# Reordering page turns, spT copies and mixed chunks in the attention stage of a hybrid decoder layer

### Which function is being tuned?

```python
xp, xs = rms_norm(hp, attn_norm), rms_norm(hs, attn_norm)
qp, kp, vp = project_qkv(xp, ...); qs, ks_, vs = project_qkv(xs, ...)
k_all = concatenate([gather_past(cache_k, page_table), ks_], axis=1)      # the same for v_all
c_p = cumsum(log_sigmoid(xp @ w_fgate + b_fgate), axis=1)                 # c_s: with the cached gates
mix_p = fox_attention(qp, kp, vp, c_p, c_p, 0, 128)                       # 16 heads, 4 key heads
mix_s = fox_attention(qs, k_all, v_all, c_s[:, past_len:], c_s, past_len, 4)
# fox_attention: softmax(q.k / sqrt(128) + c[t] - c[s], causal) @ v
hp = hp + mix_p @ w_o; hs = hs + mix_s @ w_o
hp = hp + square(relu(rms_norm(hp, mlp_norm) @ w_up)) @ w_down            # the same for hs
```

### Which lines change?

Five places are edited. PAGE_SLOT is no lower than 3, so that VectorE's first three page transposes (and the loads tied to these slots) come in slot 3 instead of 1 and 2. SyncE issues the load of gate row 1 behind the 16 loads of pages of sequence 0 instead of ahead of them. On ScalarE take_spT stands at the end of its slot, behind take_pT, s_exps and exps, instead of first. On TensorE turn_sprob moves from the end of slot lag 3 to slot lag 4, behind scores(u), and the mixed chunks move from ahead of values(u-5) to the end of the slot.

```diff
--- before.py
+++ after.py
@@ -42,7 +42,7 @@
     NU = NH * QT
     NPS = 5
     TURN_LAG, VALUE_LAG = 4, 5
-    PAGE_SLOT = [1 + n * 13 // 16 for n in range(NB * NPG)]
+    PAGE_SLOT = [max(3, 1 + n * 13 // 16) for n in range(NB * NPG)]
     LATE = NU - 2 * QT
     SEQ_SLOT = [PAGE_SLOT[NPG * b + NPG - 1] + 1 for b in range(NB)]
     assert PAGE == P and HD == P and SEQ == 4 * P and HALF * 4 <= 2048 and NPG == 8 and KC == 2 * UC
@@ -601,12 +601,12 @@
             sp.wait_ge(pages_loaded, 16)
             ahead = page_numbers(sp, 0)
             sp.wait_ge(unit_used, U_V + 2 * NKV - 1)
-            load_c_row(1)
             for p in range(NPG):
                 load_k_page(0, p, ahead[p])
             for p in range(NPG):
                 load_v_page(0, p, ahead[p])
             sp.wait_ge(kv_turned, 1)
+            load_c_row(1)
             load_c_row(2)
 
 
@@ -1068,8 +1068,6 @@
             take_kv(2)
             take_kv(4)
             for u in range(NU + VALUE_LAG):
-                for b in seq_at(u, 4):
-                    take_spT(b)
                 if u >= TURN_LAG and u - TURN_LAG < NU:
                     take_pT(u - TURN_LAG)
                 for b in seq_at(u, 2):
@@ -1082,6 +1080,8 @@
                     act.wait_ge(kv_dve, 2)
                     act.wait_ge(cdiag_made, 1)
                     nc.scalar.copy(late_v, v_tok[:, :, (NKV - 1) * P:NKV * P]).then_inc(kv_act, 1)
+                for b in seq_at(u, 4):
+                    take_spT(b)
                 if u >= VALUE_LAG and (u - VALUE_LAG) % 2:
                     take_out((u - VALUE_LAG) // 2)
                 for k in range(2):
@@ -2380,6 +2380,8 @@
             for u in range(NU + VALUE_LAG):
                 if u < NU:
                     scores(u)
+                for b in seq_at(u, 4):
+                    turn_sprob(b)
                 if u < 3:
                     for n in range(5 + 2 * u, min(7 + 2 * u, 10)):
                         turn_kv(n)
@@ -2387,17 +2389,15 @@
                     turn_out(b)
                 if u >= TURN_LAG and u - TURN_LAG < NU:
                     turn_probs(u - TURN_LAG)
-                for c in range(KC - 1):
-                    if MIXED_SLOT[c] + 2 == u:
-                        mixed_chunk(c)
                 if u >= VALUE_LAG:
                     values(u - VALUE_LAG)
                 for b in seq_at(u, 0):
                     score_seq(b)
-                for b in seq_at(u, 3):
-                    turn_sprob(b)
                 for b in seq_at(u, 4):
                     s_values(b)
+                for c in range(KC - 1):
+                    if MIXED_SLOT[c] + 2 == u:
+                        mixed_chunk(c)
 
             def last_chunks(c):
```

### What does the profiler show before the change?

One profiled execution on the slowest core, in us unless ns is written; L12 is line 12 of the kernel. 1 busy time (PEld: TensorE's weight loads), 2 busy tenths in 40 slices (PEclk: granted clock), 3 DMA queues, 4 the chain that ended last, 5 costly groups with the idle time before them and its releaser, 6 DMA issues.

```text
span 2112.6 us, 44600 instructions
## 1 busy us (share of the span) xinstructions
PE 2067.7 (98%) x17411; PEld 2012.1 (95%) x17411; DVE 1584.3 (75%) x2505; ACT 1016.4 (48%) x1935; POOL 307.4 (15%) x491
## 2 busy tenths in 40 slices
PE   9999999998999999999999999999999999999999
PEld 7999997677999899999999999989999999999999
DVE  6766655555333898888888888899888887888876
ACT  6333324446332555555555555565555554555554
POOL 2410003444010421111111111110000000000000
PEclk9999999999999999999999999999999999999999
DMA  6333337773323244545454545495555545554553
GB/s 190 97 83 90 94 94 239 262 250 122 90 82 88 68 132 133 158 132 159 129 162 128 164 126 165 124 282 156 149 144 147 147 138 148 143 146 135 164 171 107
DMA packets 437469, 303.21 MB, mean 144 GB/s; under 512 B 17651, under 2 KB 407509, under 8 KB 437061
## 3 DMA queue, kind: packets, MB, share of 16 engines
q1 hardware_dynamic: 424100, 268.68, 45.0%
q0 software_dynamic: 13168, 32.53, 4.6%
q10 hardware_dynamic: 48, 0.02, 0.0%
HBM read 261.32 MB, written 39.85 MB: 143 GB/s over the span
## 4 chain that ended last, share of the span: by engine, by line
PE 85%; DVE 6%; DMA 3%; issue 3%; ACT 2%; POOL 0%; SPq 0%; DVEq 0%; ACTq 0%
PE ps L2438 10%; PE ps L2436 10%; PE ps L2439 10%; PE ps L2498 8%; PE ps L2500 8%; PE ps L2499 8%; PE ps L2103 7%; PE ps L2104 7%; PE ps L2107 7%; DMA d_raw<-u_rows 3%; PE ps L2332 2%; PE ps L2283 2%; PE ps L2310 1%; DVE w_lo L1917 1%; PE ps L2352 1%
## 5 line engine op out<-in xcount | busy, mean ns | idle before, releaser
L2498 PE MATMUL ps<-d_fac,w_hi 128*128 128x272 f32 x1792 | 523.3, 292 | 9.8 <-DVE w_lo L1917 4.8
L2500 PE MATMUL ps<-d_fac,w_lo 128*128 128x272 f32 x1792 | 518.1, 289 | 0.0
L2499 PE MATMUL ps<-d_fac,w_hi 128*128 128x272 f32 x1792 | 516.4, 288 | 0.0
L2103 PE MATMUL ps<-act_lo,w_hi 128*128 128x272 f32 x1280 | 348.0, 290 | 5.0 <-DVE act_lo L1668 5.0
L2498 PEld LDWEIGHTS ps<-d_fac,w_hi 128*128 128x128 f32 x1792 | 337.2, 188 | 15.2 <-issue 11.9
L2104 PE MATMUL ps<-act_hi,w_hi 128*128 128x272 f32 x1280 | 345.2, 289 | 0.0
L2499 PEld LDWEIGHTS ps<-d_fac,w_hi 128*128 128x128 f32 x1792 | 337.7, 188 | 0.0
L2500 PEld LDWEIGHTS ps<-d_fac,w_lo 128*128 128x128 f32 x1792 | 337.1, 188 | 0.0
L2107 PE MATMUL ps<-act_hi,w_lo 128*128 128x272 f32 x1280 | 265.1, 288 | 0.0
L2103 PEld LDWEIGHTS ps<-act_lo,w_hi 128*128 128x128 f32 x1280 | 240.8, 188 | 8.7 <-issue 4.6
L2104 PEld LDWEIGHTS ps<-act_hi,w_hi 128*128 128x128 f32 x1280 | 241.1, 188 | 0.0
(11 more groups left out here) (302 smaller groups left out, 4382.5 us busy)
## 6 DMA issues: line engine op xcount, KB each, us to landing
w_raw<-in_w_up SPq DMA_DIRECT2D x128, 512.0 KB, 6.3
w_raw<-in_w_down SPq DMA_DIRECT2D x100, 512.0 KB, 4.9
w_raw<-in_w_qkv SPq DMA_DIRECT2D x48, 512.0 KB, 3.7
u_rows<-t_buf POOLq DMA_DIRECT2D x128, 136.0 KB, 2.1
d_raw<-u_rows SPq DMA_DIRECT2D x31, 544.0 KB, 4.1
v_page<-in_cache_v SPq DMA_DIRECT2D x64, 256.0 KB, 5.7
w_raw<-in_w_o SPq DMA_DIRECT2D x32, 512.0 KB, 3.9
d_raw<-u_rows SPq DMA_DIRECT2D x31, 408.0 KB, 5.6
```

Of the source, the lines that this page charges most:

```text
L2103: pe.matmul(out[:, a, :], wh, l[:, cols], start=start, stop=False)
L2498: pe.matmul(out, wh[:, c % 4], lo, start=start and c == 0, stop=False, skip_group_check=not start)
L2499: pe.matmul(out, wh[:, c % 4], hi, start=False, stop=False, skip_group_check=not start)
L2500: ins = pe.matmul(out, wl[:, c % 4], hi, start=False, stop=c == UC - 1, skip_group_check=not start)
```

### How fast was the old version?

| | before |
|---|---|
| median of 3 | 2112.79 us (2111.51 to 2114.22) |
| profiled execution, time / span | 2114.22 / 2112.6 us |
| PE busy | 2067.7 us (98%) |
| DVE / ACT / POOL busy | 1584.3 / 1016.4 / 307.4 us |
| chain that ended last | PE 85%, DVE 6%, DMA 3%, issue 3%, ACT 2% |
| stretch 325 to 520 us | PE busy 176.2 of 195 us |

### Faster or slower?

The edit cost 0.92% of the run time.

The changed kernel took 2132.43 us (median of 4, 2130.05 to 2134.62) beside 2113.24 us of the kernel before: ratio 1.0092, 95% interval 1.0074 to 1.0109, slower by 19 us. The profiled execution of it took 2135.82 us with a span of 2134.2 us, a little more than the timed ones.

What follows compares the result with a forecast made beforehand. TensorE was taken as the attention stage's bound, with short gaps waiting for ScalarE or VectorE. Terms +9 (copies) +2 (gate row) -2 (mixed chunks) = +9 us, taken as +6.5: 2119 us, range 2109 to 2126.

Steps and rivals of the forecast that it cites:

- The term for the copies: Attention stage: take_spT behind take_pT and exps delays s_values, 1.1 us for each of eight sequences, 9 us lost.
- The wide cycle: Cycle at 416 to 421 us: pT 0.61 and exps 0.97 us come before spT, s_values starts 1.5 us later.
- The sum was then cut from 9 to 6.5 us: Face value +9 us taken as +6.5, as ScalarE's and VectorE's work done ahead may shorten later waits.
- The late turn of sprob hides the wait for the exponentials: Attention stage: turning sprob behind the next scores hides most of the 4.6 us ahead of its eight turns.
- the strongest way to the other side: exps and pT finish during sprob's turn, spT wait doesn't grow; 4.6 + 2 us back less 2: 2108 us; chance of faster 0.2.
- The late gate row: Start of attention: row 1 lands at about 342, first normalisation ends near 344 instead of 338; 2 us stay lost.
- The mixed chunks behind the values: Attention stage: moved behind the values, they hide about 2 us of the 5.0 us waits for act_lo.

### Why was the prediction wrong?

The main cause of the 19.2 us is the place of the spT copies in ScalarE's program. With this one edit undone, the changed kernel took 2116.9 us, and with this one edit alone the kernel before rose from 2112.1 to 2125.9 us. TensorE's wait for these copies, once for each of eight sequences, is 18.3 us instead of 2.9 us. The second cause is the gate row queued behind 16 page loads, 3.6 us in the trace. The forecast had both mechanisms and the direction, but 2119 us, at most 2126, was far too little. The term for the copies was 9 us, and that edit alone measured 13.8 to 14.4 us.

- **The spT copies wait behind the copy of the turned probabilities (take_pT) and the exponentials (exps): right, but mis-sized, and this is the step that failed.** The forecast read 1.5 us from one cycle and then took 1.1 us for each of eight, 9 us, since narrow tiles would cost about 0.9 us. Added alone to the kernel before, the edit cost 13.8 us; undone alone in the changed kernel, it gave back 14.4 us. The wide cycle was read rightly, though the 0.97 us for its exponential adds two records that overlap and span 0.85 us: from the scores after the sequence's score products to its product with the values it took 8.06 us before (350.99 to 359.05) and 9.59 us after (358.36 to 367.95), 1.53 us more. But with the copies alone moved, the time from the turn of sprob (the sequence's exponentials) to the product with the values rose by 1.56, 1.68, 1.09, 1.56, 1.06, 2.14, 1.65 and 1.05 us, 11.8 us in all. No cycle, narrow tiles or not, came out as low as 0.9 us. These waits are 10.5 to 11.8 us of the 14 us. The rest shows as matmuls that took longer at a lower clock, 2.0 us against the kernel before and 5.9 us in the changed kernel; the last point of this list comes back to it.
- **The sum was then cut from 9 to 6.5 us because work done ahead might shorten later waits: too hopeful.** Beside the waits for the exponentials and the copies, TensorE stood idle for 3.7 us among the sequences in the kernel before, 3.4 us of it within the score products of the sequences. In the changed kernel that 3.4 us is 1.1 us, but 1.2 us ahead of the scores of the units are new, and with the copies at the head and the gate row first it is 2.8 us again. What came back is 1.2 us at most, not 2.5. Without the cut the forecast would have been 2122 us, still 10 us short.
- **The late turn of sprob hides the wait for the exponentials: true of the wait, not of the time.** That wait fell from 4.6 to 0.5 us, but with the copies back at the head and the gate row first, the wait for the copies rose from 2.9 to 7.7 us. The chain exp, turn, copy, values is as long as before; a link begun later ends later. So the strongest way to the other side (4.6 us of this wait and 2 us of the mixed chunks come back, 2108 us) was not there: even with the copies at the head of their slot and the gate row first, the kernel took 2114.7 us.
- **The late gate row: right, but 2 us where the trace shows 4.2 from the first turn of v to the first score products of a sequence.** The row landed 7.0 us after its issue and TensorE waited 3.24 us, about as forecast. What was missed came behind the wait: the granted clock was 0.50 from 346 to 350 us and 0.67 from 350 to 354 us, and the turns of probabilities took 0.421 us instead of about 0.27 us. With the load of the row ahead of the pages again, that stretch is back from 19.5 to 15.9 us, and the time fell by 2.4 to 3.5 us.
- **The mixed chunks behind the values: 2 us forecast, nothing gained.** The 5.0 us of waits for act_lo, the low part of the attention's output, became 4.3 us for the turned probabilities (3.1 + 1.2): ScalarE has the casts of act_hi, the high part (1.17 us for two), ahead of that copy, and in both orders TensorE stands idle in this last part, 5.5 us in all before and 4.7 us after. From the last output turn to the MLP products the four kernels with this edit took 213.1 to 214.1 us, the two without it 212.5 us.
- **The clock was not in the sum at all.** Around a wait of 1.9 to 2.5 us for spT the clock fell in five of eight cycles of the changed kernel: from the turn of p_new (the first product behind that wait) to the turn of the output these five took 22.9 us, the same five 15.7 us before. With the copies late and the gate row first it was four of eight cycles, with the copies late in the kernel before three of eight; in the three traces with the copies at the head it was none. Busy times of engines in four stretches of the changed kernel and their granted clock (PEclk, third from the end) show the wait and what followed, twice:

```profile
386.00:389.40 3.40, 1.20 (x11) 1.01 (x9) 2.92 (x11) 2.85 (x9) 1.55 (x3) 1.00 0.37 108
389.50:393.50 4.00, 4.00 (x74) 3.10 (x74) 0.28 (x1) 0.18 (x1) 0.96 (x2) 0.58 1.00 356
...
406.00:410.80 4.80, 2.53 (x19) 1.95 (x18) 3.53 (x13) 4.21 (x14) 4.80 (x8) 0.98 0.55 182
410.80:415.40 4.60, 4.59 (x78) 3.74 (x79) 0.63 (x2) 0.19 (x1) 0.43 (x1) 0.65 0.88 289
```

The kernel before has such stretches as well, at other places:

```profile
370.00:378.00 8.00, 5.98 (x27) 3.79 (x22) 2.61 (x9) 1.30 (x3) 2.63 (x3) 0.61 0.92 321
450.00:457.50 7.50, 7.46 (x54) 5.66 (x54) 4.03 (x15) 2.23 (x5) 1.28 (x3) 0.54 0.64 192
```

They are worth 8 x 0.39 + 7.5 x 0.46 = 6.6 us of full clock. So between these two traces the clock accounts for little: of the sequences' 11.9 us, 9.8 us are idle time and 2.1 us are longer matmuls. Against the changed kernel with the copies back at the head, it counts for more: the stretch is 15.3 us shorter there, 9.4 us of it idle time and 5.9 us busy time of the same matmuls (granted clock 0.99 instead of 0.95). Over the timed executions the mean granted clock was 0.996 to 0.998 before and 0.993 to 0.994 after; 0.0035 of 2130 us would be about 7 us, an estimate and an upper bound, as the clock costs only where TensorE is busy.

Two things stay open. The rest of the change (later turn of sprob, mixed chunks last, page transposes from slot 3) measured 2.6 us above the kernel before while the stretch of the eight sequences is shorter in its trace, 150.8 against 154.3 us. That is no gain of the order: idle time is 12.4 us against 11.7 us, and the shorter time is matmuls at a granted clock of 0.99 instead of 0.96. Its profiled execution also reached the first turn of v 3.1 us later, after a slow start of the program; so or in part so did three of the four traces with TensorE's new order (333.0 to 334.7 us, the fourth 332.0) and neither of the two without it (331.5 and 331.6), and six traces don't tell whether that is chance. No run moved the turn of sprob, the mixed chunks or the page transposes alone. And that the clock falls because of the longer waits is a reading of where it fell, not a test.

### What carries over to other kernels?

An eviction that another engine waits for belongs in the evicting engine's program at the place where its input is ready; behind a copy and an exponential that depend on later work, it costs their time plus what they wait for, once for every pass. Moving a step of a chain later moves the wait to the chain's next link and gains only if that link had slack: add up both waits, not the one that the edit removes. Where several costs read from rows agree in direction, don't cut their sum for slack that no row shows, and add what the clock does after each new wait.

### What did the runs show of the hardware?

TensorE's granted clock is at one of two levels in these traces, 1.00 and 0.50 (2.4 and 1.2 GHz), and mixed values are stretches that hold both. Around the wait of 3.24 us at the start of the stage, which ended at 346.98 us, it was 0.50 from 346 to 350 us, and with five waits of 1.9 to 2.5 us for the spT copies it was low in the products with the values (s_values) behind them; in the cycle at 389.5 us the 64 matmuls of s_values took 3.26 us instead of 1.95 us. Not every such wait did it: after 2.54 us at 365.4 us the same 64 matmuls took 1.95 us. And it fell without a wait for the copies: in the kernel before it was 0.61 from 370 to 378 us, behind a pause of 2.02 us within the score products, and 0.54 from 450 to 457.5 us, where the last pause was 0.47 us. The Trainium skill, page "TensorE: Matmul & The Clock Gate", section "What's actually happening", says that a clock gate lets the array run at 1.2 or 2.4 GHz depending on how busy it has lately been; the two levels in this trace agree with it.
